# Seven additions moved from the last pair of experts to the middle of the loop, and four spare weight places used by one more pair

**Profiler page.** One profiled execution on the slowest core, in us unless ns is written; L12 is line 12 of the kernel. 1 busy time (PEld: TensorE's weight loads), 2 busy tenths in 40 slices (PEclk: granted clock), 3 DMA queues, 4 the chain that ended last, 5 costly groups with the idle time before them and its releaser, 6 DMA issues.

```text
span 1289.2 us, 15517 instructions
## 1 busy us (share of the span) xinstructions
PE 1184.0 (92%) x6148; PEld 629.1 (49%) x6148; DVE 356.9 (28%) x699; ACT 255.2 (20%) x393; POOL 229.5 (18%) x113
## 2 busy tenths in 40 slices
PE   6989999999899999999998989998898989899997
PEld 6978997888734434343342423232332424232332
DVE  3568865534412211121121112020210211120101
ACT  4776554455300000000000000000000000000002
POOL 6749956773300000000000000000000000000000
PEclk9999999999899999999999999999999999999998
DMA  7635624455989999999999999999999999999995
GB/s 218 213 99 163 196 99 134 161 193 225 357 354 425 423 404 427 424 429 423 429 422 430 427 426 425 427 425 426 427 424 429 423 430 423 430 423 427 426 423 214
DMA packets 81188, 454.51 MB, mean 353 GB/s; under 512 B 9904, under 2 KB 38752, under 8 KB 48256
## 3 DMA queue, kind: packets, MB, share of 16 engines
q1 hardware_dynamic: 79408, 452.85, 86.5%
q10 hardware_dynamic: 1744, 1.14, 0.3%
HBM read 452.92 MB, written 1.05 MB: 352 GB/s over the span
## 4 chain that ended last, share of the span: by engine, by line
PE 55%; DMA 20%; POOL 10%; issue 10%; DVE 3%; ACT 1%; POOLq 0%; SPq 0%; DVEq 0%; ACTq 0%
PE misc L1300 22%; DMA ring<-in_w_gate_up_dram 20%; PE misc L1349 16%; POOL w_lo L556 10%; PE misc L1256 5%; PE wide L985 2%; PE wide L963 2%; PE wide L1268 1%; PE misc L1285 1%; PE wide L992 1%; PE misc L1393 1%; DVE scratch L1844 1%; DVE scratch L1860 1%; ACT scratch L872 1%; PE misc L1310 1%
## 5 line engine op out<-in xcount | busy, mean ns | idle before, releaser
L1300 PE MATMUL misc<-ring,scratch 128*64 128x512 f32 x1984 | 449.1, 600 | 33.5 <-DMA ring<-in_w_gate_up_dram 33.3
L1300 PEld LDWEIGHTS misc<-ring,scratch 128*64 128x64 f32 x1984 | 137.2, 137 | 326.4 <-issue 274.5
L556 POOL TENSOR_TENSOR w_lo<-ring,w_hi 128x1024 fp32r<-128x1024 f32 x88 | 223.2, 2553 | 102.4 <-ACT w_hi L641 102.2
L1349 PE MATMUL misc<-ring,scratch 128*64 128x512 f32 x960 | 209.3, 594 | 11.3 <-ACT scratch L872 11.3
L1843 DVE TENSOR_SCALAR scratch<-misc 128x512 f32<-128x512 f32 x32 | 22.1, 692 | 520.7 <-PE misc L1300 520.7
L1349 PEld LDWEIGHTS misc<-ring,scratch 128*64 128x64 f32 x960 | 69.6, 137 | 140.7 <-issue 138.9
L641 ACT ACTIVATE w_hi<-ring 128x1024 fp32r<-128x1024 f32 x88 | 92.6, 1057 | 76.0 <-PE wide L963 48.9
L963 PE MATMUL wide<-aT_hi,w_hi 128*128 128x256 f32 x384 | 79.4, 289 | 3.6 <-DVE aT_lo L1509 3.6
L963 PE MATMUL wide<-aT_lo,w_hi 128*128 128x256 f32 x384 | 78.6, 287 | 0.0
L1256 PE MATMUL misc<-scratch,h 128*128 128x128 f32 x512 | 66.6, 290 | 10.0 <-DVE scratch L1844 8.4
L1256 PEld LDWEIGHTS misc<-scratch,h 128*128 128x128 f32 x512 | 63.6, 202 | 13.5 <-issue 12.1
(11 more groups left out here) (286 smaller groups left out, 989.0 us busy)
## 6 DMA issues: line engine op xcount, KB each, us to landing
ring<-in_w_gate_up_dram SPq DMA_DIRECT2D x123, 2048.0 KB, 23.2
ring<-in_w_down_dram SPq DMA_DIRECT2D x128, 1024.0 KB, 24.7
ring<-in_w_in_dram SPq DMA_DIRECT2D x20, 1024.0 KB, 5.4
ring<-in_w_kv_dram SPq DMA_DIRECT2D x8, 1024.0 KB, 5.2
ring<-in_w_out_dram SPq DMA_DIRECT2D x8, 1024.0 KB, 5.0
ring<-in_w_q_dram SPq DMA_DIRECT2D x4, 1024.0 KB, 5.0
ring<-in_w_o_dram SPq DMA_DIRECT2D x4, 1024.0 KB, 5.1
xbc<-in_w_gate_up_dram SPq DMA_DIRECT2D x2, 2048.0 KB, 11.6
```

What stands on the lines that cost most here:

```text
L556: pool.tensor_tensor(w_lo[:, n % UNITS, :, :], slot_view(slot)[:, KH * half:KH * (half + 1), :], w_hi[:, n % UNITS, :, :], ALU.subtract).t ...
L1300: last = pe.matmul(ps[SLOTS * half:SLOTS * (half + 1), n * BANK:(n + 1) * BANK], xsel[:, k, SLOTS * b:SLOTS * (b + 1)], src[:, at:at + BAN ...
L1349: last = pe.matmul(pair_ps[0][SLOTS * b:SLOTS * (b + 1), n * BANK:(n + 1) * BANK], actT[:, b, f % 4, SLOTS * (f // 4):SLOTS * (f // 4 + 1) ...
```

**Starting point.**

- time, median of 3 runs: 1290.13 us (1288.48 to 1290.21)
- profiled execution: its own time, its span: 1291.35 us, 1289.2 us
- TensorE (PE) busy: 1184.0 us, 92%
- VectorE (DVE), ScalarE (ACT), GpSimd (POOL) busy: 28%, 20%, 18%
- moved by DMA: 454.51 MB, mean 353 GB/s
- share of the chain that ended last: PE 55%, DMA 20%, POOL 10%

**Reference program.**

```python
N_EXPERTS, TOP_K, D_MODEL, D_FF = 32, 4, 1024, 1024
logits = (xt @ w_router + b_router)
top_val, top_idx = lax.top_k(logits, TOP_K)
gate = jax.nn.softmax(top_val, axis=-1)
...
def expert_block(args):
    xb, e = args
    gu = xb @ w_gate_up[e] + b_gate_up[e]          # 1024 x 2048
    g_ = jnp.minimum(gu[..., ::2], SWIGLU_LIMIT)
    u_ = jnp.clip(gu[..., 1::2], -SWIGLU_LIMIT, SWIGLU_LIMIT)
    act = (u_ + 1.0) * (g_ * jax.nn.sigmoid(SWIGLU_ALPHA * g_))
    return act @ w_down[e] + b_down[e]             # 1024 x 1024
...
h = h + moe_ffn(rmsnorm(h, norm_moe[l]), ...)      # gate-weighted sum over a token's experts
...
return rmsnorm(h, norm_final)
```

**Modification.** For the third pair the loads follow the second pair's pattern: its chunks 4 to 7 go to the four extra places, so they wait for the second pair's chunks 4 to 7, which were there before, and its down chunks 16 to 19 follow into ring places 4 to 7. The third pair leaves the loop. The three additions of h and the four of the down biases leave the last pair; the loop over pairs is cut in two, and all seven stand between the eighth and ninth pair. The counts of landed loads are adapted, and some names.

```diff
-FIRST, SECOND, STEADY, LAST, SPILL = range(5)
+FIRST, EARLY, STEADY, LAST, SPILL = range(5)
+EARLY_PAIRS = 2
...
-            if kind == SECOND and 4 <= n < 8:
+            if kind == EARLY and 4 <= n < 8:
                 return RING + n - 4
...
+            def early_pair(p):
+
+                experts = (2 * p, 2 * p + 1)
+
+                def loads(items, load, start, stop, free):
+                    for n, size in items:
+                        if start <= n < stop:
+                            free(n + size - 1)
+                            load(experts, EARLY, n, size)
+
+                ups, downs = up_loads(EARLY), down_loads(EARLY)
+                if p == 1:
+                    loads(ups, load_up, 0, 4, lambda n: used(sp_, 0, n))
+                    for n, size in down_loads(FIRST):
+                        used(sp_, 0, n + size - 1 - RING)
+                        load_down((0, 1), FIRST, n, size)
+                    loads(ups, load_up, 4, 8, lambda n: used(sp_, 0, n + 8))
+                else:
+                    loads(ups, load_up, 0, 4, lambda n: used(sp_, p - 1, n + RING))
+                    loads(ups, load_up, 4, 8, lambda n: used(sp_, p - 1, n))
+                loads(downs, load_down, 16, 20, lambda n: used(sp_, p - 1, n))
+                loads(ups, load_up, 8, 12, lambda n: used(sp_, p - 1, n + RING))
+                loads(ups, load_up, 12, 16, lambda n: used(sp_, p, n - RING))
+                loads(downs, load_down, 20, 24, lambda n: used(sp_, p, n - RING))
+
+            for p in range(1, 1 + EARLY_PAIRS):
+                early_pair(p)
...
-            with sp_.Fori(2, PAIRS - 1) as p:
+            with sp_.Fori(1 + EARLY_PAIRS, PAIRS - 1) as p:
                 refill(p, STEADY, (p * 2, p * 2 + 1))
...
-                def in_first(k):
-                    if k in (1, 3, 5):
-                        add_h((k + 1) // 4, (k + 1) // 2 % 2)
-                    if k == 7:
-                        add_down_bias(0, 0)
-
...
-                    if k == 5:
-                        for t, half in ((0, 1), (1, 0), (1, 1)):
-                            add_down_bias(t, half)
-
...
-                gate_up(p, LAST, 0, in_first)
+                gate_up(p, LAST, 0, lambda k: None)
...
-            with pe.Fori(2, PAIRS - 1) as p:
+            for p in range(2, 1 + EARLY_PAIRS):
+                experts(p, EARLY)
+            with pe.Fori(1 + EARLY_PAIRS, PAIRS // 2) as p:
+                experts(p, STEADY)
+            for t in range(T):
+                for half in range(2):
+                    if t + half > 0:
+                        add_h(t, half)
+                    add_down_bias(t, half)
+            with pe.Fori(PAIRS // 2, PAIRS - 1) as p:
                 experts(p, STEADY)
```

More of the change, by code:

```diff
@@ L284, in up_loads @@
         def up_loads(kind):
-            if kind == SECOND:
+            if kind == EARLY:
                 return [(0, 1), (1, 1)] + [(n, 2) for n in range(2, 2 * UP_CHUNKS, 2)]
@@ L291, in down_loads @@
         def down_loads(kind):
-            size = 1 if kind == LAST else DOWN_LOAD
+            size = DOWN_LOAD if kind in (STEADY, SPILL) else 1
             return [(n, size) for n in range(2 * UP_CHUNKS, PAIR_CHUNKS, size)]
@@ L302, in load_count @@
             now += of_kind(FIRST)
-            if kind == SECOND:
-                return now
-            now += of_kind(SECOND)
+            if kind == EARLY:
+                return now + (p - 1) * of_kind(EARLY)
+            now += EARLY_PAIRS * of_kind(EARLY)
             if kind == STEADY:
-                return p * of_kind(STEADY) + (now - 2 * of_kind(STEADY))
-            now += (PAIRS - 3) * of_kind(STEADY)
+                return p * of_kind(STEADY) + (now - (1 + EARLY_PAIRS) * of_kind(STEADY))
+            now += (PAIRS - 2 - EARLY_PAIRS) * of_kind(STEADY)
             if kind == LAST:
@@ L321, in down_part, with turn_of @@
                 return at // 4, at % 4
-            return (at % 2, at // 2) if DOWN_ROWS == 2 else (at // 2 % 2, at // 4 * 2 + at % 2)
+            return (at % 2, at // 2) if DOWN_ROWS == 2 or kind in (FIRST, EARLY) else (at // 2 % 2, at // 4 * 2 + at % 2)
         def down_chunk(kind, b, m):
             return next(n for n in range(2 * UP_CHUNKS, PAIR_CHUNKS) if down_part(kind, n) == (b, m))
-        def turn_of(n):
-            if n < 2 * UP_CHUNKS:
+        def turn_of(kind, n):
+            if n < 2 * UP_CHUNKS or kind == LAST:
                 return n
-            b, m = down_part(STEADY, n)
+            b, m = down_part(kind, n)
             return 2 * UP_CHUNKS + 2 * m + b
@@ L478, in refill @@
                     if n < RING:
-                        used(sp_, p - 1, turn_of(n + size - 1 + RING))
+                        used(sp_, p - 1, turn_of(STEADY, n + size - 1 + RING))
                     else:
@@ L1318, in in_second @@
                 def in_second(k):
-                    if k == 1 and kind in (SECOND, STEADY):
-                        combine(p - 1, FIRST if kind == SECOND else STEADY)
+                    if k == 1 and kind in (EARLY, STEADY):
+                        combine(p - 1, FIRST if kind == EARLY and p == 1 else STEADY)
                 up_bias(p, 0)
                 gate_up(p, kind, 0, lambda k: None)
-                if kind == SECOND:
+                if kind == EARLY:
                     pe.wait_ge(hot_made, 1)
@@ L1439, in _ @@
             last.then_inc(spill_filled, 1)
-            experts(1, SECOND)
+            experts(1, EARLY)
             pe.wait_ge(xsel_made, 6)
```

**Effect.** The edit hardly moved the run time (-0.21%).

The kernel took 1287.91 us (median of 12, 1285.02 to 1289.12) against 1290.14 us (median of 12) before: ratio 0.9979, 95% interval 0.9971 to 0.9987. That is 2.2 us faster by the medians and 2.7 us by the ratio (1.7 to 3.7), where 6.7 us were forecast, and outside the range. The profiled execution has a span of 1286.1 us (its own time 1288.38 us), 3.1 us shorter than the one before.

A forecast was written before the change was run, and what follows sets the result against it. The prediction held that the weight stream sets the pace from the third pair on, except in the last pair, where TensorE is late. 1290.1 - 5.0 (last pair) - 1.7 (hole) = 1283.4 us, range 1280.5 to 1286.5.

The forecast's parts named there:

- The seven additions leave the path: Last pair: taking out 7.0 us of TensorE work, less some 2 us of new waits for chunks, returns 5.0 us.
- The additions cost nothing in the middle: Between eighth and ninth pair: the same 7.0 us fall on an engine with waits to spare, priced at nothing.
- The hole gives back 1.7 us: Weight stream at 450 to 456 us: 0.9 MB or 2.1 us missing; part may reopen one pair later, so 1.7 us.
- the end of the weights: Last pair: weights landed by about 1270.8 us, when the DMA share drops to 0.32; TensorE, not the stream, is late.

**Why the prediction was wrong.**

The time fell by 2.2 us (1290.14 to 1287.91 us; 2.7 us by the ratio) where 6.7 us were forecast as the sum of two terms, 5.0 us in the last pair and 1.7 us from a hole in the weight stream. The first term nearly came, in part by luck. The second did not.

**The seven additions leave the path: the mechanism held, the size was partly luck.** 7.0 us of matrix work were to go, with 2 us of waits for weights taking their place. In the traces the stretch from the last gate/up landing of the 15th pair to the end shrank from 95.7 to 91.4 us, so by 4.3 us instead of 5.0. The waits in the last pair grew to 3.3 us at gate/up chunks (0.18, 1.35, 1.20 and 0.58 us) and 0.4 us at a down chunk; from start to start of the matmuls they lengthened the path by 4.5 us, over twice what was allowed. Against that, 1.7 us came back that nobody had counted: before, the last two gate/up chunks of the pair took 5.35 us, in a stretch at half clock, instead of 3.6 us. With the additions alone moved the kernel took 1287.21 us, 3.6 us less than before (2.2 to 5.0 us), as fast as the whole change or faster.

**The additions cost nothing in the middle: right.** The gate/up chunk that was multiplied from 780.18 us on before and from 781.39 us after is 1.2 us late; two pairs on, behind the additions, the same chunk is at 898.29 and 899.46 us, again 1.2 us. The engine had the waits to absorb 7.0 us within two pairs.

**The hole gives back 1.7 us: this is the step that failed.** The hole at 450 to 456 us was filled, from 262, 197 and 369 GB/s to 442, 401 and 426. It was priced by bytes: 0.9 MB, 2.1 us, less 0.4 us that might come back. The kernel waits for landings, and a load lands with the slowest of sixteen parts. The first part of each load did land 2.3 us earlier, relative to the kernel before, behind the hole than ahead of it. But the hole had also been the place where the late parts caught up: before, the sixteen landings of one load went from 2.3 us apart to 0.6 us across it, so that the first part lost 2.4 us there and the slowest only 0.8 us; after, they stayed 3.1 us apart. In the trace with the additions alone moved, which keeps the hole, the first part lost 2.2 us across it and the slowest nothing. So the hole had cost the part that the kernel waits for 0 to 0.8 us, not 1.7. A hole made on purpose further on confirms it: the first part lost 5.8 us there and the slowest 2.8 us, while the landings closed up from 3.8 to 0.8 us, and the kernel took 1290.28 us, which is the time of the kernel before to within 1.7 us, and not some 3 us more. The prediction took the end of the weights, too, from the share of the DMA engines (about 1270.8 us): the first part of the last load landed at 1270.46 us, the last part at 1272.57 us.

**The change's own code: a cost that was put at nothing, but not a larger one than before.** The third pair outside the loop and the second copy of the loop raise the instruction fetches in 500 to 1200 us from one to five, of 16 KB each. In both traces of the change the slowest part lost 1.6 us at the one at 556 to 558 us, and the spread of a load went from about 3 to 4.5 us and stayed there. With the four places alone the fetch at that point cost the slowest part nothing. All steps of the slowest part outside the holes, from 374 us to the 15th pair, add up to 1.7 and 1.9 us in the traces of the change, 1.6 us with the places alone, 1.8 us before and 2.1 us with the additions alone, and all lie near fetches: whether a fetch hits the slowest part differs from trace to trace. That fetches cost time is shown by TensorE's loops over the pairs written out: there were 24 such fetches, the spread grew to 7.9 us, and the kernel took 1291.69 us, 3.8 us more than the change, with the same work on the same data in the same order. The trace does not say which part a fetch goes with; that it is one part is read from the steps: with the loops written out the lags of the sixteen landings behind the first, added up, grew by 1.0 to 2.2 us at each fetch.

**What the stream brought in all: 0.2 to 1.1 us in single traces.** With the places alone the kernel took 1289.34 us, ratio 0.9992 (0.9983 to 1.0001), 1.0 us less than before, between 2.2 less and 0.1 more. From the load that landed at 374 to 377 us, ahead of all that the change touches, to the last gate/up chunk of the 15th pair the traces show 818.4 us twice for the change and 818.3 us with the places alone, against 819.4 us before and 818.6 us with the additions alone. In the profiled executions before and after, the last pair gave 4.3 us and this stretch 0.9 us. The spans differ by only 3.1 us, since the kernel after was 2.1 us late at that load already (376.23 and 374.13 us), which the change cannot have caused. The main cause of the miss that the runs show is that the hole, priced at 1.7 us, had cost the slowest part of the stream, for which the kernel waits, only 0 to 0.8 us. Of the 4.0 to 4.5 us that are missing to the forecast this is 0.9 to 1.7 us, and the last pair is another 0.7 us by the traces or 1.4 us by the time with the additions alone moved; the remaining 1 to 3 us are not explained.

The Trainium skill, page "DMA: Bandwidth & Descriptors", section "Why a DMA increments its semaphore by 16 and not by 1", says that a transfer runs on up to 16 DMA engines that finish independently, and that only the full count of 16 means that all has landed; the trace agrees, with sixteen records for each load, 0.8 to 8.3 us apart from 600 us on. The Trainium skill, page "Perfetto Trace Analysis", section 'What "DMA-bound" means', counts specific DMA engines among the things that a kernel can be bound on; the trace with the loops written out fits that, where the first part of the last load landed at 1269.18 us and the last part, for which the kernel waits, at 1277.46 us.

**What stays open.** The two parts measured alone, 3.6 and 1.0 us, add up to more than the whole change, 2.7 us by the ratio and 2.3 us when it was timed again beside them; the intervals (0.9961 to 0.9983 for the additions alone, 0.9971 to 0.9987 and 0.9970 to 0.9994 for the whole change) leave it open whether the places cost the additions some of their gain. How late the slowest part is at 441 us also varies from run to run for no cause in the change: 2.0 us between the landings in the trace before, 2.3 to 4.9 us in the six others. Most of that comes where a load near 365 us and the next at 374 to 377 us land, beside a fetch at 364 to 366 us: the slowest part lost 1.3 us there in the trace before and 2.1 to 3.4 us in the others. No run told why it varies.

**What to carry to other kernels.**

Price a hole in a saturated stream by the last of the landing records, not by the missing bytes: look at how far the sixteen records of one load lie apart ahead of the hole and behind it, because what the slow parts catch up there is not lost. A stream that never pauses keeps every delay of every part, so code that is unrolled or copied beside it can cost more than its bytes; move work into loops that are already fetched, or leave it off the stretch. Work on an engine that waits for the stream was free here, and the same work in the last pair, where TensorE was behind the stream, was not.

**What the runs showed of the hardware that was not expected.**

A fetch of 16 KB of instructions, 0.02 MB in a stream of 426 GB/s, takes 1.07 us and sets one part of the stream back by up to 1.6 us, for good, until the stream pauses.

TensorE's clock. Before, it was granted 0.50, its lower level of 1.2 GHz, at 1257 to 1261 us, after it had worked from 1219.33 us on with no wait for weights; the columns are as in the windows above, the clock third from the end.

```profile
1257.00:1259.00 2.00, 2.00 (x7) 0.69 (x8) 0.00 (x0) 0.00 (x0) 0.00 (x0) 0.68 1.00 418
1259.00:1261.00 2.00, 2.00 (x6) 0.49 (x4) 0.00 (x0) 0.00 (x0) 0.00 (x0) 0.50 1.03 430
```

The same stretch after the change, where the engine waited 3.3 us for weights in the pair, stayed at 1.00, 2.4 GHz. The fall is in both traces with the additions in the last pair and in none of the five without them. Seven traces show the coincidence; no run took the cause apart. Not every execution need have the fall: of 35 executions of the kernel before, 17 with a mean granted clock of 0.989 took 1291.5 us on average and 12 with 0.991 took 1289.1 us, and which fall was missing there is not on record. So the clock's part of the gain in the last pair may differ from one execution to the next.
